# A conditioned four-layer decoder trunk on eight cores: the order of the first loads, the place of some out projections and statistics, and who norms two of eight chunks

### What does this kernel compute?

```python
def rmsnorm(x, g):
    return x * rsqrt(mean(x * x, -1) + EPS) * g

for l in range(4):                       # x: (4, 8192, 1024) f32
    shift, scale, gate = split(silu(c) @ ada_w[l] + ada_b[l], 3)
    h = rmsnorm(x, norm_g[l]) * (1 + scale) + shift
    if l < 2:                            # pooling mixer, width 2048
        u, z = split(h @ w_in, 2)
        p = causal_multiscale_pool(u)    # windows 2, 4, 8, 16 by group, minus u
        y = (einsum(p, w_group) * a_scale * silu(z)) @ w_out
    else:
        if l == 2:                       # one shared K/V, 2 KV heads of 64
            kv = (rmsnorm(x, kv_norm_g) * (1 + kv_scale) + kv_shift) @ w_kv
        q, z = split(h @ w_in, 2)        # 16 heads, window 128, sinks, relative bias
        y = (attention(q, kv) * silu(z)) @ w_out
    x = x + gate * y
return rmsnorm(x, final_g)
```

### What does the change do?

At the start the load of the second group's merge inputs waits for the seventh row of scale; the rows of shift wait, four at a time, for the merge inputs; item 1 has its own row of inverse norms (`rsv`); the second group's merge moves behind item 1's u projections. In the attention blocks the third out projection moves ahead of unit 1's scores. Chunks 6 and 7 of blocks 1 to 15 are multiplied by the inverse norm on GpSimd, in place, and scaled into h on ScalarE; VectorE keeps six chunks, and adds three of the residuals behind the unit's normalisation. Block 1's statistics move into block 0, those of the final norm of block 14 behind two out projections of block 15, and the exponential of the bias table is cut into four pieces among block 0's q evictions.

```diff
+        def rsv(n):
+
+            return ub[:, 4, 0:512] if n == 1 else rs[:, :width(n)]
...
-                if g > 0:
+                if 0 < g < 3:
                     pe_merge(pe, 0, g - 1, 0)
                 pe_u(pe, 1, g)
+                if g == 3:
+                    pe_merge(pe, 0, 2, 0)
                 if g > 0:
                     pe_merge(pe, 0, g - 1, 1)
...
-            if n > 0:
+            if n > 1:
                 act.wait_ge("v_h", (n - 1, 7))
-            act.activation(out=rs[:, :T], in_=pb[0][:, :T], func=AF.Ln, bias=epsb[:], scale=1.0 / D).then_inc("a_rs", (n, 0))
+            act.activation(out=rsv(n), in_=pb[0][:, :T], func=AF.Ln, bias=epsb[:], scale=1.0 / D).then_inc("a_rs", (n, 0))
             act.wait_ge("a_rs", (n, 0))
-            act.activation(out=rs[:, :T], in_=rs[:, :T], func=AF.Exp, scale=-0.5).then_inc("a_rs", (n, 1))
...
-                    pool.wait_ge("d_x11", 1)
+
+                    pool.wait_ge("d_w6", SCALE + 6)
...
+                if q % 4 == 0:
+                    sp.wait_ge("d_b%d" % (1 + q // 4), (0, 2 - q // 4))
...
-                pe.wait_ge("v_h", ("b", n, k))
+                if n > 0 and k > 5:
+                    pe.wait_ge("a_h", (n, k))
+                else:
+                    pe.wait_ge("v_h", ("b", n, k))
...
-            pe_bstats(pe, 1)
             for n in range(15):
 
                 if n > 0:
                     pe_out(pe, n - 1, 0)
                     pe_out(pe, n - 1, 1)
+                    pe_out(pe, n - 1, 2)
                 pe_scores(pe, n, 1)
-                if n > 0:
-                    pe_out(pe, n - 1, 2)
                 pe_pv(pe, n, 0)
                 if n > 0:
                     pe_out(pe, n - 1, 3, 0, 4)
                 pe_scores(pe, n, 2)
                 pe_tr(pe, n, 0)
+                if n == 0:
+                    pe_bstats(pe, 1)
...
+            pe_out(pe, 14, 0)
             pe_scores(pe, 15, 1)
             for u in range(8):
-                pe_out(pe, 14, u, 0, 4)
+                if u < 7:
+                    pe_out(pe, 14, u + 1, 0, 4)
                 pe_pv(pe, 15, u)
-                pe_out(pe, 14, u, 4, 8)
+                if u < 7:
+                    pe_out(pe, 14, u + 1, 4, 8)
                 if u < 6:
                     pe_scores(pe, 15, u + 2)
                 pe_tr(pe, 15, u)
-            pe_bstats(pe, ("f", 14))
             for c in range(8):
                 pe_out(pe, 15, c)
+                if c == 1:
+                    pe_bstats(pe, ("f", 14))
...
+            if n > 0 and c > 5:
+                act.wait_ge("v_gs", 4)
+                act.wait_ge("v_mod", 96 + SHIFT)
+                act.activation(out=hkv(n, c), in_=xn[:, c * 512:(c + 1) * 512], func=AF.Identity,
+                               bias=mods[:, 96 + c:97 + c], scale=gs[:, 32 + c:33 + c]).then_inc("a_hk", (n, c))
+                return
...
+        def act_h(act, n, c):
+
+            act.wait_ge("g_n", (n, c))
+            act.wait_ge("v_gs", bl(n))
+            act.wait_ge("p_bz", (n - 1, 7))
+            l8 = bl(n) * 8
+            act.activation(out=h2[:, c * 512:(c + 1) * 512], in_=xn[:, c * 512:(c + 1) * 512], func=AF.Copy,
+                           scale=gs[:, l8 + c:l8 + c + 1]).then_inc("a_h", (n, c))
...
-            for hf in range(2):
-                act.wait_ge("d_eb", 0)
-                act.activation(out=E[:, hf, :], in_=xr01[:, hf, :], func=AF.Exp).then_inc("a_E", hf)
+                if c >= 4:
+
+                    hf, o = (c - 4) // 2, (c % 2) * 1024
+                    act.wait_ge("d_eb", 0)
+                    act.activation(out=E[:, hf, o:o + 1024], in_=xr01[:, hf, o:o + 1024], func=AF.Exp).then_inc(
+                        "a_E", (hf, c % 2))
             for c in range(8):
                 act_bz(act, 0, c)
-                if c >= 4:
-                    act_bsq(act, 1, (2 * (c - 4),))
+                if 3 <= c < 7:
+                    act_bsq(act, 1, (2 * (c - 3),))
             act_exp(act, 0, 0, 0)
             act_exp(act, 0, 0, 1)
-            act_brs(act, 1)
...
+                    if n == 0 and u == 0:
+                        act_brs(act, 1)
+                    if n < 15 and u == 1:
+                        act_h(act, n + 1, 6)
+                        act_h(act, n + 1, 7)
...
-        H_UNIT = ((0, 1), (2, 3), (4, 5), (6, 7))
+        H_UNIT = ((0, 1), (2, 3), (4,), (5,))
...
-                    if n < 15 and u in (0, 3):
+                    if n < 15 and (u == 3 or u == 0 and n > 0):
                         for c in H_UNIT[u]:
                             dve_bh(dve, n + 1, c)
-                    if n > 0 and u < 4:
-                        dve_bres(dve, n - 1, (2, 3, 5, 7)[u])
+                    if n > 0 and u == 0:
+                        dve_bres(dve, n - 1, 2)
                     dve_post(dve, n, u)
+                    if n > 0 and 0 < u < 4:
+                        dve_bres(dve, n - 1, 2 * u + 1)
                     if u < 7:
                         dve_pT(dve, n, u + 1)
                     if u not in (0, 7):
                         dve_bm(dve, n, u)
                     if n > 0 and u in (1, 2):
                         dve_bres(dve, n - 1, 2 * u + 2)
+                    if n == 0 and u == 1:
+                        for c in H_UNIT[0]:
+                            dve_bh(dve, n + 1, c)
                     if n < 15 and u in (1, 2):
                         for c in H_UNIT[u]:
                             dve_bh(dve, n + 1, c)
                     if u in (4, 5) and n < 7:
-                        for c in range(4 * (u - 4), 4 * (u - 4) + 4):
+                        for c in range(3 * (u - 4), 3 * (u - 4) + 3):
                             dve_nk(dve, n + 1, c)
...
+            dve_bres(dve, 14, 0)
             for u in range(8):
                 dve_post(dve, 15, u)
                 if u < 7:
                     dve_pT(dve, 15, u + 1)
                 dve_bm(dve, 15, u)
-                dve_bres(dve, 14, u)
+                if u < 7:
+                    dve_bres(dve, 14, u + 1)
...
+        def pool_n(pool, n):
+            pool.wait_ge("a_rs", ("b", n, 1))
+            pool.wait_ge("a_sq", ("b", n, 6))
+            for c in (6, 7):
+                xc = xn[:, c * 512:(c + 1) * 512]
+                pool.tensor_tensor(out=xc, in0=xc, in1=rs[:], op=ALU.mult).then_inc("g_n", (n, c))
...
+            for n in range(1, 8):
+                pool_n(pool, n)
...
+            pool_n(pool, 8)
+            pool_n(pool, 9)
             pool.wait_ge("p_bo", (7, 7))
             load(wo2, "bo", 1, "d_bo")
+            for n in range(10, 16):
+                pool_n(pool, n)
...
+                sp.wait_ge("v_h", ("b", n - 1, 5))
+                sp.wait_ge("a_h", (n - 1, 7))
```

More of the change, by code:

```diff
@@ L111 @@
           "v_bm v_y v_ident v_asw "
-          "g_const d_init d_cr0 d_cr1 d_x00 d_x01 d_x10 d_x11 d_s00 d_s01 d_s10 d_s11 d_w0 d_w1 d_w2 d_w3 d_w4 d_w5 d_w6 d_w7 d_g0 d_g1 "
+          "g_n a_h g_const d_init d_cr0 d_cr1 d_x00 d_x01 d_x10 d_x11 d_s00 d_s01 d_s10 d_s11 d_w0 d_w1 d_w2 d_w3 d_w4 d_w5 d_w6 d_w7 d_g0 d_g1 "
           "d_t0 d_t1 d_a0 d_a1 d_b0 d_b1 d_b2 d_b3 d_z0 d_z1 d_z2 d_z3 d_o0 d_o1 d_o2 d_o3 d_o4 d_o5 d_o6 d_o7 "
@@ L505, in act_rs @@
             act.wait_ge("g_const", "eps")
-            if n > 0:
+            if n > 1:
                 act.wait_ge("v_h", (n - 1, 7))
-            act.activation(out=rs[:, :T], in_=pb[0][:, :T], func=AF.Ln, bias=epsb[:], scale=1.0 / D).then_inc("a_rs", (n, 0))
+            act.activation(out=rsv(n), in_=pb[0][:, :T], func=AF.Ln, bias=epsb[:], scale=1.0 / D).then_inc("a_rs", (n, 0))
             act.wait_ge("a_rs", (n, 0))
-            act.activation(out=rs[:, :T], in_=rs[:, :T], func=AF.Exp, scale=-0.5).then_inc("a_rs", (n, 1))
+            act.activation(out=rsv(n), in_=rsv(n), func=AF.Exp, scale=-0.5).then_inc("a_rs", (n, 1))
         def act_merge(act, l, g, half):
@@ L557, in act_start @@
                 act_u(act, 0, g)
-                if g > 0:
+                if 0 < g < 3:
                     act_merge(act, 0, g - 1, 0)
                 act_u(act, 1, g)
+                if g == 3:
+                    act_merge(act, 0, 2, 0)
                 if g > 0:
@@ L661, in dve_h @@
                 dve.scalar_tensor_tensor(out=hv(n, c), in0=xv(n, c)[:, 0, :], scalar=gs[:, l * 8 + c:l * 8 + c + 1],
-                                         in1=rs[:, :width(n)], op0=ALU.mult, op1=ALU.mult).then_inc("v_h", (n, c))
+                                         in1=rsv(n), op0=ALU.mult, op1=ALU.mult).then_inc("v_h", (n, c))
         def dve_pool(dve, n, g, j):
@@ L1014, in stat_bank @@
         def stat_bank(key):
-            if isinstance(key, tuple) and key[1] < 15:
+            if key == 1 or isinstance(key, tuple) and key[1] < 15:
                 return pq[banks[("st", key)]]
@@ L1120, in pe_bstats @@
                 pe.wait_ge("a_rs", ("b", -1, 0))
-            elif isinstance(key, tuple):
```

(27 more changed lines are left out.)

### What did one profiled run look like?

One profiled execution on the slowest core, in us unless ns is written; L12 is line 12 of the kernel. 1 busy time (PEld: TensorE's weight loads), 2 busy tenths in 40 slices (PEclk: granted clock), 3 DMA queues, 4 the chain that ended last, 5 costly groups with the idle time before them and its releaser, 6 DMA issues.

```text
span 2603.8 us, 42127 instructions; the slowest of 8 cores (2578.4 to 2603.8 us)
## 1 busy us (share of the span) xinstructions
PE 2418.0 (93%) x14252; PEld 1152.1 (44%) x14252; DVE 1621.0 (62%) x3396; ACT 1170.5 (45%) x1577; POOL 46.2 (2%) x86
## 2 busy tenths in 40 slices
PE   2999999999999999999999997999999999999986
PEld 1554444444445444444444443444444444444442
DVE  3848567665543767766776653666666556666666
ACT  2434223432252422432243245666666556666653
POOL 0100000000000000000000010000000000000000
PEclk7999999999999999999999998999999999999998
DMA  9857537443045544553453342222222531332221
GB/s 240 146 146 130 130 88 132 114 118 101 19 140 160 109 134 99 148 140 126 109 142 114 99 145 91 98 98 98 98 98 98 211 100 69 118 122 113 98 82 66
DMA packets 51216, 304.99 MB, mean 117 GB/s; under 512 B 6528, under 2 KB 6528, under 8 KB 28032
## 3 DMA queue, kind: packets, MB, share of 16 engines
q1 hardware_dynamic: 41904, 232.56, 26.1%
q0 software_dynamic: 9104, 69.74, 14.8%
HBM read 276.32 MB, written 95.68 MB: 143 GB/s over the span
## 4 chain that ended last, share of the span: by engine, by line
PE 60%; DVE 18%; issue 9%; DMA 7%; ACT 4%; DVEq 1%; SPq 1%; ACTq 0%; POOLq 0%
PE pb L72 41%; PE pq L72 15%; DMA stg<-adaT 4%; DVE xb L102 3%; DVE sS L99 3%; DVE hb L102 2%; PE pv L72 2%; DVE P L93 2%; DVE stg L102 2%; DMA xs_d<-xb 1%; DMA wz<-adaT 1%; ACT L78 1%; ACT P L78 1%; DVE m L93 1%; PE ps L72 1%
## 5 line engine op out<-in xcount | busy, mean ns | idle before, releaser
L72 PE MATMUL pb<-hb,wu 128*128 128x512 bf16 (+2 forms) x2304 | 482.0, 367 | 28.7 <-DVE hb L102 22.8
L72 PE MATMUL pb<-hb,wz 128*128 128x512 bf16 (+2 forms) x2304 | 470.1, 362 | 1.0 <-DVE bias_sb L90 1.0
L72 PE MATMUL pb<-mb,wo 128*128 128x512 bf16 (+1 forms) x2176 | 456.7, 371 | 0.5 <-DVE mb L93 0.3
L78 ACT ACTIVATE zb<-pb,bias_sb 128x512 bf16<-128x512 f32 (+2 forms) x288 | 177.8, 653 | 576.4 <-PE pb L72 522.2
L78 ACT ACTIVATE P<-ps 128x1024 bf16<-128x1024 f32 x256 | 252.8, 1021 | 242.2 <-PE ps L72 242.0
L72 PEld LDWEIGHTS pb<-hb,wu 128*128 128x128 bf16 x2304 | 221.5, 99 | 280.1 <-issue 43.8
L72 PEld LDWEIGHTS pb<-hb,wz 128*128 128x128 bf16 x2304 | 216.8, 98 | 242.0 <-issue 1.5
L72 PEld LDWEIGHTS pb<-mb,wo 128*128 128x128 bf16 x2176 | 209.0, 98 | 245.2 <-issue 6.5
L78 ACT ACTIVATE ub<-pb,asw 128x512 f32<-128x512 f32 (+2 forms) x288 | 187.4, 655 | 287.6 <-PE pb L72 255.0
L72 PE MATMUL pq<-m,wo 128*128 128x512 bf16 x1024 | 245.7, 383 | 14.9 <-DVE xb L102 9.6
L99 DVE TENSOR_TENSOR_SCAN sS<-ub,cs 128x512 f32<-128x512 f32 x192 | 246.3, 1283 | 16.6 <-ACT ub L78 12.2
(11 more groups left out here) (116 smaller groups left out, 1945.9 us busy)
## 6 DMA issues: line engine op xcount, KB each, us to landing
xb<-xs_d SPq DMA_DIRECT2D x70, 1024.0 KB, 7.0
stg<-adaT SPq DMA_DIRECT2D x96, 512.0 KB, 4.2
xs_d<-xb SPq DMA_DIRECT2D x43, 1024.0 KB, 4.6
xb<-xf SPq DMA_DIRECT2D x16, 1024.0 KB, 9.6
stg<-xs_d SPq DMA_DIRECT2D x10, 1024.0 KB, 7.5
y<-xb SPq DMA_DIRECT2D x9, 1024.0 KB, 4.3
wz<-adaT SPq DMA_DIRECT2D x16, 512.0 KB, 23.9
xs_d<-stg SPq DMA_DIRECT2D x5, 1024.0 KB, 3.9
```

The lines of the kernel that those rows point to most:

```text
L72: return Issued(self, self.eng and self.eng.matmul(*a, **k))
L78: return Issued(self, self.eng and self.eng.activation(*a, **k))
```

### What were the times without the change?

| | before |
|---|---|
| median of 3 runs | 2604.83 us (2598.73 to 2604.93) |
| the profiled execution's own time | 2605.59 us |
| its span, slowest core | 2603.8 us (cores 2578.4 to 2603.8) |
| PE busy | 2418.0 us (93%) |
| DVE busy | 1621.0 us (62%) |
| ACT busy | 1170.5 us (45%) |
| POOL busy | 46.2 us (2%) |
| granted TensorE clock, by core | 0.980 to 0.982 |

### What was predicted before the run?

The prediction took the DMA engines to set the pace at the start and TensorE to be nearly always busy in a block; 8 + 14 + 6 = 28 us off 2604.8 gave 2577 us, range 2560 to 2597.

### Did it help?

Change in run time: -0.8%.

| | before | after |
|---|---|---|
| median of 4 runs | 2604.34 us | 2584.83 us |
| ratio | | 0.992, 95% interval 0.9905 to 0.9936 |
| median over the eight cores, median of the runs in which no core's clock was under 0.975 | 2592.1 us (7 runs, taken beside the first set of experiments) | 2573.0 us (3 runs) |

One of the four runs of after, at 2690.57 us, had one die at a lower clock (without it the median is 2582.66 us), and it and such runs of the other kernels are left out of the ratios, of the median core and of the times of the experiments.

What follows compares the result with a forecast made beforehand.

Steps and rivals of the forecast that it cites:

- 8 us from the start: Start: with merge inputs held back, scale's last row comes 10 us earlier; late merge inputs and shift rows take back 2.
- 6 from the ends: Block 0 and last block: waits on VectorE's sums of squares (4.0 and 4.7 us) move behind matmuls, 3 us each.
- net 1.0 us over 14 blocks, 14 us: Attention blocks: the gain at unit 3 against the later unit 0, net 1.0 us a block, 14 us in all.
- 1.8 us gained at unit 3: Unit 3's transpose: with two chunks off VectorE and the residual behind the normalisation, its wait goes, about 1.8 us.
- 0.6 lost at unit 0: Unit 0: unit 1's scores come behind the third out projection, so P times V starts about 0.6 us later.
- the way to the other side: Blocks: GpSimd's multiplies slow VectorE, and ScalarE holds back exponentials, 2.5 us a block or 35, ending at 2612; slower 0.05.
- still waits for the first residual (1.07 us), as it did: Attention blocks, third out projection: its wait for the first residual stays at 1.07 us.

Runs made afterwards that it cites:

- the first set of experiments: One of two sets of follow-up experiments; the kernel before, timed again beside it, had a median core of 2592.1 us.

### Why was the prediction right in direction and range, and wrong about the blocks?

The forecast was 2577 us, 28 less than before, with a range of 2560 to 2597. It came as 2584.83, 19.5 us less. The sum was put together as 8 us from the start, 14 from the blocks, 6 from the ends; the traces of before and after show 10.7, a loss of 2.3, and 9.4. That the time still lies in the range is in part luck: two terms that came out larger stood in for the one that was missing.

**The main cause of the gain is the start.** With the start's part of the change alone, the median of the eight cores took 2580.7 us against 2592.1: 11.4 of the 19.1 us that the whole change saves by that measure. The forecast named the mechanism (the rows of scale share the transfers with merge inputs that aren't needed yet) and undersized it: the last row was reduced 15.4 us earlier, not 10, and 10.7 us of that remained at the first out projection, not 8 (10.7 to 14.2 in the six kernels with this start). What it didn't see is that holding the merge inputs back isn't enough. With the wait for the seventh row of scale as the only edit, TensorE stood 10.39 us for those inputs and kept a lead of 2.3 us; with the start's other edits, which give it item 1's projections to do in that gap, the lead was 13.1 us.

**The ends gave 9.4 us, not 6.** Block 0 is 4.0 us shorter and the last block with the end 5.4. The waits of 4.0 and 4.7 us on the sums of squares are gone from the trace; the other edits of these two blocks weren't run apart.

**The step that failed is "net 1.0 us over 14 blocks, 14 us".** Blocks 1 to 14 together took 872.4 us after and 870.1 before. (The forecast's own terms, 1.8 us gained at unit 3 and 0.6 lost at unit 0, make 1.2 and not 1.0; it gives no reason for the step between.) Three terms make up what was measured:

- The gain at unit 3 is there: its transpose waits 0.18 us instead of 1.46, and from the transpose before it to this one the block takes 5.35 us instead of 6.68. That is 1.3 us, not the 1.8 of the forecast. Putting all eight chunks back on VectorE made a block without a dip of the clock 0.7 to 1.4 us longer.
- The loss at unit 0 was told as 0.6 us, and the scores' place with the residuals' cost 0.61 to 0.64 us when all eight chunks were put back on VectorE. But the two chunks that VectorE forms there took 2.96 us instead of 1.41 beside GpSimd's multiplies of 2.94 us. With those multiplies cut to 8 columns they took 1.41 us and a block was 0.55 us shorter. The forecast named this slowdown only as the way to the other side, with ScalarE held up too. In the trace of after TensorE had no wait left on an exponential in blocks 1 to 14, so ScalarE wasn't held up as feared. So a block without a dip of the clock gained 0.1 us (block 11) to 0.8 (block 2), and block 8 lost 0.3. The Trainium skill ("SBUF — State Buffer", section "SBUF: two separate sides") has VectorE and GpSimd take a common pair of ports by an exclusive lock, also for a VectorE instruction with two SBUF inputs against a GpSimd one that reads SBUF. These rows agree: the two VectorE instructions with two SBUF inputs took 1.29 and 1.75 us instead of 0.74 each, and GpSimd's second multiply took 1.71 us where its first took 1.27, while the pair of residuals that was running as GpSimd began, with one input in PSUM, kept its 1.41 us.
- The term that was missing is TensorE's clock. The third out projection needs the PSUM bank of the first, and so waits until VectorE has added the first residual. With unit 1's scores no longer in between, TensorE stands 2.19 us in one piece. Right behind it the clock fell to 1.2 GHz for 3.4 us in 62 of 104 blocks (blocks 1 to 14 without 7, on eight cores); before, with the wait in pieces of 0.40 and 1.07 us, in none. A block with a dip took 61.2 us instead of 60.2. With the scores put back in between and nothing else changed, 7 dips were left, a block without one stayed at 60.26 us, and the fourteen blocks took 7.7 us less, 864.7, which is 5.4 under before. The Trainium skill ("TensorE: Matmul & The Clock Gate", section "A second HAM failure mode: psum-queue depth-cycling") tells of a kernel in which short idle stretches between groups of matmuls, from cycling through PSUM banks, made the clock swing between its two levels. This trace agrees, with a wait of 2.19 us for a bank.

The forecast said that the third out projection "still waits for the first residual (1.07 us), as it did". That is where it went wrong: the start of that matmul is fixed by the residual, so taking work from in front of it lengthens the wait.

The two losses are also not a sum. The scores moved back brought nothing to a block without a dip with GpSimd's full multiplies (60.26 us against 60.24), and 0.7 us with the ones of 8 columns (58.99 against 59.69), since in the first case VectorE is the limit of unit 0: its transpose then waited 1.40 us for VectorE, and 0.19 in the second. Both edits together left the median of the cores at 2547.3 us, 25.7 under the kernel after, with two chunks not normalised in full.

What stays open: why a dip follows in 62 of the blocks and not in all (in blocks 9 and 14 on all eight cores, in the others on two to seven), how the start's gain divides among its other three edits, and why the one wait alone gave the median of the cores 5.6 us when its lead at the first out projection was 2.3.

### What carries over to other kernels?

When a matmul's start is set by a bank coming free, don't move work from in front of it to behind it: the work isn't saved, and the longer idle piece can cost the clock as well. Before elementwise work goes to an idle GpSimd, look at what VectorE does in the same microseconds, since two-input work from SBUF there can grow: here 1.41 us became 2.96 beside 2.94 us of multiplies. A transfer that is held back for a more urgent one needs other work on the engine that waits for it, or the stall only moves.

### What did the runs show of the hardware that was not expected?

- A wait of TensorE of 2.19 us, in blocks that are otherwise full of matmuls (55.4 of 60.2 us in one of them), was followed within 1.7 us by a clock of 1.2 GHz for 3.4 us in 62 of 104 blocks, at 19.1 to 20.7 us of the block each time, where the wait ends at 19.1. With the same wait cut into 0.41 and 1.07 us the clock fell in 7 of 104 and at another place, 26.2 to 26.9 us into the block, behind waits of 1.40 us (to 24.5) and 0.40 (to 26.1).
- A dip costs 1.0 us in a block of 60.2 us, and 1.5 us in the shorter one of 59.7 (61.2 with the dip in both): faster work beside the wait gave back nothing where the clock fell.
- A pair of VectorE instructions with two f32 SBUF inputs each went from 1.41 to 2.96 us beside two GpSimd multiplies, and slowed the second of these: GpSimd's took 1.27 and 1.71 us, VectorE's 1.29 and 1.75.
